# Three experts' weights in 4 MB transfers instead of 2 MB halves, near the end of a mixture of experts

**Profiler page.** The page is one execution under the profiler, slowest core; times in us unless marked ns, Lnnn a source line. Parts: engine busy times, 40 slices in busy tenths (PEclk is TensorE's granted clock), DMA queues, the critical chain, the costliest instruction groups (busy, mean ns, idle before and its releaser), DMA issues.

```text
span 1231.1 us, 21141 instructions
## 1 busy us (share of the span) xinstructions
PE 1217.2 (99%) x7773; PEld 557.3 (45%) x7774; DVE 475.5 (39%) x918; ACT 188.8 (15%) x321; POOL 246.8 (20%) x438
## 2 busy tenths in 40 slices
PE   9999999999999999999999999999999999999997
PEld 7666666778433333333433333333334333333332
DVE  6878967435522222222322222222233222222224
ACT  4741024334300000100000000000000000000002
POOL 2077860000211111111111111111111211111100
PEclk9999999999999999999999999999999999999999
DMA  8324232895999999999999999999999999999995
GB/s 234 103 69 130 85 122 75 261 397 209 378 416 425 428 428 428 408 435 429 434 432 428 434 433 427 437 431 429 434 431 429 437 429 430 435 425 427 427 427 230
DMA packets 61189, 440.51 MB, mean 358 GB/s; under 512 B 11838, under 2 KB 40290, under 8 KB 42884
## 3 DMA queue, kind: packets, MB, share of 16 engines
q1 hardware_dynamic: 59940, 439.50, 86.6%
q10 hardware_dynamic: 1216, 0.56, 0.2%
HBM read 438.18 MB, written 1.87 MB: 357 GB/s over the span
## 4 chain that ended last, share of the span: by engine, by line
PE 74%; DMA 7%; DVE 1%; ACT 0%; issue 0%; SPq 0%; DVEq 0%; ACTq 0%
PE psum L1061 33%; PE psum L1106 16%; DMA big<-in_w_gate_up_dram 7%; PE psum L1025 7%; PE psum L1011 5%; PE psum L616 4%; PE psum L594 3%; PE psum L907 2%; PE psum L1071 1%; PE psum L1092 1%; DVE acc L2063 0%; PE psum L923 0%; ACT big L1353 0%; PE psum L936 0%; PE psum L978 0%
## 5 line engine op out<-in xcount | busy, mean ns | idle before, releaser
L1061 PE MATMUL psum<-big 128*64 128x512 f32 x2048 | 471.7, 597 | 2.5 <-DMA big<-in_w_gate_up_dram 2.4
L2013 DVE TENSOR_TENSOR acc<-acc,psum 128x512 f32<-128x512 f32 (+1 forms) x192 | 123.1, 682 | 569.3 <-PE psum L1025 567.1
L1061 PEld LDWEIGHTS psum<-big 128*64 128x64 f32 x2048 | 138.0, 136 | 303.6 <-issue 287.1
L1106 PE MATMUL psum<-big 128*64 128x512 f32 x1024 | 226.8, 595 | 0.0
L616 PE MATMUL psum<-big 128*128 128x320 f32 x576 | 161.1, 436 | 0.0
L1535 POOL COPY big<-uT 96x64 bf16 x32 | 7.5, 234 | 647.8 <-PE psum L1092 647.1
L1106 PEld LDWEIGHTS psum<-big 128*64 128x64 f32 x1024 | 70.7, 137 | 134.1 <-issue 127.9
L616 PEld LDWEIGHTS psum<-big 128*128 128x128 f32 x576 | 107.5, 190 | 47.9 <-issue 5.5
L1025 PE MATMUL psum<-big 64*128 64x512 f32 (+1 forms) x384 | 106.7, 632 | 0.0
L1402 ACT ACTIVATE big<-big 128x512 f32<-128x512 f32 x32 | 20.2, 632 | 538.2 <-DVE big L2036 538.2
L1544 POOL TENSOR_SCALAR big<-cst,big 128x128 f32<-128x128 f32 x96 | 75.1, 793 | 7.7 <-POOL big L1539 7.7
(11 more groups left out here) (296 smaller groups left out, 843.9 us busy)
## 6 DMA issues: line engine op xcount, KB each, us to landing
big<-in_w_gate_up_dram SPq DMA_DIRECT2D x40, 4096.0 KB, 22.5
big<-in_w_gate_up_dram SPq DMA_DIRECT2D x42, 2048.0 KB, 15.5
big<-in_w_down_dram SPq DMA_DIRECT2D x20, 4096.0 KB, 23.3
big<-in_w_down_dram SPq DMA_DIRECT2D x19, 2048.0 KB, 16.6
big<-in_w_in_dram SPq DMA_DIRECT2D x18, 1024.0 KB, 5.4
big<-in_w_gate_up_dram SPq DMA_DIRECT2D x12, 1024.0 KB, 8.6
big<-in_w_down_dram SPq DMA_DIRECT2D x8, 1024.0 KB, 9.3
big<-in_w_s_glu_dram SPq DMA_DIRECT2D x8, 512.0 KB, 4.0
```

The source lines that it names most:

```text
L1061: mm = pe.matmul(psum[SLOT * hf:SLOT * hf + SLOT, GB + gu, :], xeT[:, 4 * (c % 2) + 2 * k + c // 2, :], hidden(big[:, base:base + FF], hf) ...
L1106: mm = pe.matmul(psum[SLOT * hf:SLOT * hf + SLOT, DB, :], hT[:, m, c, :], big[:, base:base + 512], start=False, stop=(c == DN_CHUNKS - 1 a ...
L2013: v.tensor_tensor(x, x, psum[0:n, CB + hf, :], ALU.add).then_inc(S("added"), 1)
```

**Starting point.**

- time, three executions: 1234.11 us median (1232.62, 1234.11, 1234.25)
- the profiled execution: its time, its span: 1232.76 us, 1231.1 us from the first to the last instruction
- mean granted clock of TensorE: 0.999 of full speed
- TensorE matmul busy: 1217.2 us, 99% of the span
- VectorE, ScalarE, GpSimd busy: 39%, 15%, 20%
- DMA: 440.51 MB, 358 GB/s over the span

**Task.**

```python
gu = jnp.dot(xb, w_gate_up[e]) + b_gate_up[e]        # xb: up to a block of rows, 1024 wide
g = jnp.minimum(gu[:, :D_FF], SWIGLU_LIMIT)
up = jnp.clip(gu[:, D_FF:], -SWIGLU_LIMIT, SWIGLU_LIMIT)
hdn = (up + 1.0) * (g * jax.nn.sigmoid(SWIGLU_ALPHA * g))
return jnp.dot(hdn, w_down[e]) + b_down[e]
```

**Change tried.** Experts 28, 29 and 30 are loaded by `load_pairs` instead of `load_halves`; expert 31 keeps its halves.

```diff
@@ -578,8 +578,9 @@
             with sp.Fori(*PAIRS) as turn_:
                 for r in range(TURN):
                     load_pairs(turn_, r)
-            for e in range(PAIRS[1] * TURN, NE):
-                load_halves(e // TURN, e % TURN)
+            for r in range(TURN - 1):
+                load_pairs(PAIRS[1], r)
+            load_halves(PAIRS[1], TURN - 1)
```

**Effect.** The edit hardly moved the run time (+0.23%).

The changed kernel takes 1236.29 us (median of 12 executions, 1235.60 to 1236.57), the kernel before 1233.38 us in the same comparison (1232.62 to 1234.25). The ratio is 1.0023, with an interval of 1.0015 to 1.0031: 2.9 us slower. The profiled execution has a span of 1234.7 us against 1231.1.

The account below looks back on a forecast made before the run. The weight stream was taken to bound experts 25 to 27, TensorE those in halves. Six waits of 0.48 us make 2.88; on the median 1234.11 that gives 1237.0 us, 0.23% slower, range 1234.1 to 1238.7.

Parts of the forecast that it names:

- The stream sets the pace in pairs, TensorE in halves: Experts 25 to 27 in pairs take 29.15 us each at the stream's pace; from expert 28, halves, 28.19 at TensorE's.
- Six waits of 0.48 us: First and third chunks of experts 28 to 30: TensorE waits for whole pairs, expert 31 starting 2.88 us later.
- Expert 31 neither loses nor recovers: Expert 31: halves land 3.8 us or more early, so no wait, but the 2.88 us delay stays.
- Fewer issues and later issues cost nothing: SP: nine issues and waits go, pairs issued about 3.5 to 5 us later, hidden by 28 us of queue.
- The stream gains 0.8 us and nobody uses it: Weight stream: nine pairs save 0.09 us each, ending at about 1213.0, but TensorE waits for none of the last rows.
- The down weights' landing is hidden: Experts 28 to 30: down weights land 9.7 us behind the third chunk, TensorE reaches them 12.0 behind; no wait.
- The level: Whole kernel: the 2.88 us step put on the median of three executions, 1234.11, giving 1237.0 us.
- Rival A: From 1086 us to the end: the median's extra 1.35 us are late matmuls, so step 1.5, 1235.6 us; chance 0.14.
- Rival B: First pairs of experts 28 to 30: larger transfers quicken the stream, no wait left, 1234.1 by the median; chance 0.04.
- rival C: Later pair issue, first at about 1076.5: queue runs dry, stream stops up to 4.6 us once, 1241.6; chance 0.05.

Follow-up runs that it names:

- the halves with a pair's waits: Against the kernel before: halves throughout, but in experts 28 to 30 issued two at a time behind the wait for both slots; 1232.96 us, 0.9997.
- the pairs with a lead: Changed kernel without the transfer of expert 28's first pair, its semaphores raised instead; 1233.44 us, ratio 1.0001 to the kernel before.
- down pairs alone: Against the kernel before: in experts 28 to 30 only the down weights come as a pair, other chunks as halves; 1234.28 us, 1.0008.
- the four traces that should agree: Kernel before, one register move replaced by a maximum, halves issued two at a time, changed kernel without expert 28's first pair transfer; stretch 124.78 us each.

**Why the prediction was right, point by point.**

- **The stream sets the pace in pairs, TensorE in halves: right, and shown.** With pairs in expert 28, 29, 30 and 31 the waits go on, one kernel after the other; with a lead of one pair they vanish. The forecast says it of experts 25 to 27, and only from about expert 24 on does it hold: the pairs ahead of these run at TensorE's pace.
- **Six waits of 0.48 us: right.** The chunks behind them start at 1106.66, 1116.47, 1135.81, 1145.52, 1164.94 and 1174.66; with the 0.78 us by which this execution lies later all are within 0.1 us of the forecast starts. The sum was right as a sum over three whole experts, but the experiments show that 0.48 is no price of a wait: it is what the stream falls behind between two looks at it, and with fewer looks each finds more (by the starts about 1.1 with one an expert, 2.9 after two experts without).
- **Expert 31 neither loses nor recovers: right.** No wait in the changed kernel, and its first chunk is 2.88 us later, as forecast. Pairs in expert 31 cost one more us, as in the others.
- **Fewer issues and later issues cost nothing: right.** The later issue is shown by the halves with a pair's waits, which keep the number of issues; the pairs with a lead have fewer and later ones, and their stretch is that of before.
- **The stream gains 0.8 us and nobody uses it: right,** 0.7.
- **The down weights' landing is hidden: right in the changed kernel,** where TensorE has lost its lead already. It does not hold for down pairs alone, which cost 0.8 us by the medians and 1.7 in the trace, 0.6 of it by the late transfer.
- **The level.** 1237.0 was the step on a median of three; over 12 executions the median of before is 1233.38 instead of 1234.11, so the changed kernel came out at 1236.29. The step was forecast as 2.88 and measured as 2.91. That these two agree to 0.03 us is luck, as the ratio's interval allows 1.8 to 3.8 us; the 2.87 us of the two traces is the better witness.
- **Rival A** (longer executions are late on TensorE's side, step 1.5) does not hold: the four traces that should agree differ by up to 1.2 us in where the stream lies at expert 27, and by nothing behind it, and the ratio's interval leaves out a step of 1.5. **Rival B** (no wait left) and **rival C** (the queue runs dry) have nothing in the trace: pairs still land at the same distance, and issue to landing stays between 29.2 and 30.4 us.
- **A reading that was off:** the slices of the page from 340 us on show 408 to 437 GB/s, not 425 to 437. Nothing in the sum hangs on it.

What stays open is why the stream lies up to 1.4 us later in one execution than in another with the same code ahead. A version that beats the kernel before was not found, and none was tried beyond these. At the end itself 1.0 us lies between the last row's landing (1213.77) and its use at about 1214.7; whether any order of transfers can have it was not tested.

**What to carry to other kernels.**

Where, as at the end of this kernel, a stream of weights is a little slower than the engine that reads it, and the engine has caught up with it, the engine's time ends with the stream plus the work on the last piece that it waited for; small pieces buy a lead once, worth the time of what need no longer be waited for, and it pays only if it is spent at the end. So use large transfers first and small ones last, and place the change where the lead just lasts: earlier is spent too soon (+0.8 us here), and a single large piece behind it takes the whole lead back (+3.4 us from one expert). Idle time recorded ahead of a matmul understates such waits; take the distance of starts from landing to landing, and compare executions from a common row onward, which here repeated to 0.01 us where medians resolved about 1. One trace is still one execution: look in it for a transfer that landed late before a difference is put down to the edit.

**What the runs showed of the hardware that was not expected.**

Executions of the same code shift as a whole: the row of expert 27's third chunk moved by 1.4 us among eleven traces, while the stretch behind it repeated to 0.01 us in the four kernels that should agree. Single transfers landed late, by 0.6 and 0.25 us in two of the traces, and the stream did not make it up. And the transfer size shows in the stream even with about 28 us of transfers queued: 9.715 us for a pair against 9.80 for two halves, 0.9%.
